# First stage of a two-layer encoder: order of the norm loads, latents, rotation tables and weight units

## The edit

The loads of `norm_mix` and `norm_ffn` stay at the start of ScalarE's program and go into `gain_rows`; the three small ones come behind the load of the root table, go into `few_rows`, and are turned between units 1 and 2. Units 4 and 5 are split ahead of `norm(0)`. The latents are made before the rotation tables. The sines stand behind `high` of unit 8, the Exp of the lambda terms behind that of unit 11, and the lambda product on TensorE between units 10 and 11.

```diff
--- before.py
+++ after.py
@@ -226,11 +226,12 @@
         oT_hi = [o_flat[0].rearrange("p (c t) -> p c t", c=KC // 2), aT_hi]
         oT_lo = [o_flat[1].rearrange("p (c t) -> p c t", c=KC // 2), aT_lo]
         gain = [sb(f"gain{i}", [P, D]) for i in range(2)]
-        gain_cols = sb("gain_cols", [P, 3 * P // KC])
+        gain_cols = sb("gain_cols", [P, 4 * P // KC])
 
 
         r_cos, r_sin = (gain[1][:, i * P:(i + 1) * P].rearrange("p (t c) -> p t c", t=TOKS) for i in range(2))
-        gain_rows = gain[1][0:GAIN_ROWS, 2 * P:3 * P]
+        gain_rows = gain[1][0:NORM_ROWS, 2 * P:3 * P]
+        few_rows = gain[1][0:GAIN_ROWS - NORM_ROWS, 3 * P:4 * P]
 
 
         ARENA = 15232
@@ -282,7 +283,7 @@
 
         assert MOE_END + TILE <= ARENA
         raw += [arena[:, a:a + TILE] for a in (0, TILE, MOE_END)]
-        spare = sb("spare", [P, 16])
+        spare = sb("spare", [P, 32])
 
         with ExitStack() as only_attention:
             def sb_attention(name, shape):
@@ -374,6 +375,7 @@
         h_ready = sem("h_ready")
         turned, tT_hi, tT_lo = sem("turned"), sem("tT_hi"), sem("tT_lo")
         x_turned, xT_hi, xT_lo = sem("x_turned"), sem("xT_hi"), sem("xT_lo")
+        few_rows_loaded = sem("few_rows_loaded")
         gain_rows_loaded, gains_turned, gains_ready = sem("gain_rows_loaded"), sem("gains_turned"), sem("gains_ready")
         r_ready = sem("r_ready")
         rotated = sem("rotated")
@@ -661,7 +663,15 @@
                                             accum_out=lat_sq[:, t, i:i + 1])
                         chain(ins)
                 sc.activation(lat_sd[:, :, :], lat_sq[:, :, :], ACT.Sqrt, bias=eps_t[:, 0:1]).then_inc(lat_sd_ready, 1)
-                high(place, range(8, 12))
+                if l == 0:
+                    high(place, [8])
+                    sc.wait_ge(angles, 1)
+                    sc.activation(sines[:, 0, :, :], angle[:, :, :], ACT.Sin)
+                    sc.activation(sines[:, 1, :, :], angle[:, :, :], ACT.Sin, scale=0.5).then_inc(sines_ready, 1)
+                high(place, range(9 if l == 0 else 8, 12))
+                if l == 0:
+                    sc.wait_ge(dots, 1)
+                    sc.activation(lam_exps[:, :, :], lam_dots[:, :, :], ACT.Exp).then_inc(lam_exp, 1)
                 sc.wait_ge(lat_turned, 2 * l + 1)
                 for c in range(2):
                     at = NORM_ROWS + 2 * l + c
@@ -746,27 +756,24 @@
                                   bank[banks[t]][:, 0:chunks * P].rearrange("p (c t) -> p c t", c=chunks),
                                   ACT.Copy).then_inc(aT_hi_ready, 1)
 
-            at = 0
-            for norm_w in (norm_mix, norm_ffn, mla_q_norm, mla_kv_norm, da_subln):
-                rows = norm_w.shape[0] * norm_w.shape[1] // P
-                sc.dma_start(gain_rows[at:at + rows, :],
+            for i, norm_w in enumerate((norm_mix, norm_ffn)):
+                sc.dma_start(gain_rows[i * DEPTH * KC:(i + 1) * DEPTH * KC, :],
                              norm_w.rearrange("l (c p) -> (l c) p", p=P)).then_inc(gain_rows_loaded, 16)
-                at += rows
             sc.wait_ge(consts, CONSTS)
             root_table()
+            at = 0
+            for norm_w in (mla_q_norm, mla_kv_norm, da_subln):
+                rows = norm_w.shape[0] * norm_w.shape[1] // P
+                sc.dma_start(few_rows[at:at + rows, :],
+                             norm_w.rearrange("l (c p) -> (l c) p", p=P)).then_inc(few_rows_loaded, 16)
+                at += rows
             sc.wait_ge(gains_ready, 1)
             turn_x(0, 0)
             high(Place(0, 0), [0], REST)
             turn_x(0, 1)
             high(Place(0, 0), range(1, 4), REST)
+            high(Place(0, 0), [4, 5])
             norm(0)
-
-            sc.wait_ge(angles, 1)
-            sc.activation(sines[:, 0, :, :], angle[:, :, :], ACT.Sin)
-            sc.activation(sines[:, 1, :, :], angle[:, :, :], ACT.Sin, scale=0.5).then_inc(sines_ready, 1)
-            sc.wait_ge(dots, 1)
-            sc.activation(lam_exps[:, :, :], lam_dots[:, :, :], ACT.Exp).then_inc(lam_exp, 1)
-            high(Place(0, 0), [4, 5])
             attention(0)
 
 
@@ -1024,24 +1031,33 @@
 
             def attention(l):
                 place = Place(UNIT0[l], TILE0[l])
-                low(place, range(AHEAD if l else RING, 8))
+                low(place, range(AHEAD if l else 7, 8))
+                ve.wait_ge(lat_sd_ready, l + 1)
+                chain(ve.reciprocal(lat_r[:, :, :], lat_sd[:, :, :]))
+                for t in range(TOKS):
+                    for i, (a, n) in enumerate(((0, Q_RANK), (Q_RANK, KV_RANK))):
+                        ins = ve.tensor_scalar(latent[:, t, a:a + n], rest[:, t, a:a + n], lat_r[:, t, i:i + 1], None, ALU.mult)
+                ins.then_inc(lat_ready, 1)
+                low(place, [8])
                 if l == 0:
                     tables()
                 scaled_tables()
                 ve.wait_ge(v_copied, 2 * l + 1)
                 for t in range(TOKS):
                     chain(rotate(k_pe[:, t, :].unsqueeze(1), rest[:, t, Q_RANK + KV_RANK:].unsqueeze(1), t, 1, ROPE // 2, DA_DIM))
-                ve.wait_ge(lat_sd_ready, l + 1)
-                chain(ve.reciprocal(lat_r[:, :, :], lat_sd[:, :, :]))
-                for t in range(TOKS):
-                    for i, (a, n) in enumerate(((0, Q_RANK), (Q_RANK, KV_RANK))):
-                        ins = ve.tensor_scalar(latent[:, t, a:a + n], rest[:, t, a:a + n], lat_r[:, t, i:i + 1], None, ALU.mult)
-                ins.then_inc(lat_ready, 1)
-                low(place, range(8, 12))
+                low(place, range(9, 12))
+                if l == 0:
+                    ve.wait_ge(lam_exp, 1)
+                    ve.tensor_tensor(lam_diff[:, :], lam_exps[:, 1, :], lam_exps[:, 0, :], ALU.subtract).then_inc(lam_ready, 1)
                 rotate_da(l, 0, q_rot, (2, 3))
                 ve.wait_ge(lat_turned, 2 * l + 2)
                 at = NORM_ROWS + Q_ROWS + l
                 ve.tensor_scalar(ckT[:, :], bank[1][:, 0:S], gain_cols[:, at:at + 1], None, ALU.mult).then_inc(ckT_ready, 1)
+                if l == 0:
+                    ve.wait_ge(lam_spread, 1)
+                    for i in range(DEPTH):
+                        ins = ve.tensor_scalar(neg_lam[:, i:i + 1], bank[7][:, 2 * P + i:2 * P + i + 1], -lambda_init(i), None, ALU.add)
+                    ins.then_inc(lam_done, 1)
                 low(place, range(12, 14))
                 rotate_da(l, 1, k_rot, (4, 5))
                 low(place, [14])
@@ -1158,18 +1174,9 @@
                             ins = ve.tensor_tensor(cos_t[:, t, a + i * n:a + (i + 1) * n], s_half, s_half, ALU.mult)
                 chain(ins)
                 chain(ve.tensor_scalar(cos_t[:, :, :], cos_t[:, :, :], -2.0, 1.0, ALU.mult, ALU.add))
-                ve.wait_ge(lam_spread, 1)
-                for l in range(DEPTH):
-                    ins = ve.tensor_scalar(neg_lam[:, l:l + 1], bank[7][:, 2 * P + l:2 * P + l + 1], -lambda_init(l), None, ALU.add)
-                ins.then_inc(lam_done, 1)
-                ve.wait_ge(lam_done, 1)
 
             ve.wait_ge(gains_turned, 1)
-            n = NORM_ROWS + Q_ROWS + KV_ROWS
-            ve.tensor_copy(gain_cols[:, 0:n], bank[7][:, 0:n])
-            for l in range(DEPTH):
-                ins = ve.tensor_scalar(gain_cols[:, n + l:n + l + 1], bank[7][:, n + l:n + l + 1], 1.0 - lambda_init(l), None, ALU.mult)
-            chain(ins)
+            chain(ve.tensor_copy(gain_cols[:, 0:NORM_ROWS], bank[7][:, 0:NORM_ROWS]))
             ve.sem_inc(gains_ready, 1)
             turn_x(0, 0)
             low(Place(0, 0), [0], REST)
@@ -1177,10 +1184,16 @@
             ve.tensor_copy(pos_row[:, :], pos_i[:, :]).then_inc(pos_ready, 1)
             turn_x(0, 1)
             low(Place(0, 0), range(1, 4), REST)
+            low(Place(0, 0), [4, 5])
             norm(0)
+            low(Place(0, 0), [6])
 
             ve.wait_ge(pos_turned, 1)
             chain(ve.tensor_copy(pos_f[:, :], bank[7][:, P:P + TOKS]))
+            n = NORM_ROWS + Q_ROWS + KV_ROWS
+            ve.tensor_copy(gain_cols[:, NORM_ROWS:n], bank[7][:, NORM_ROWS:n])
+            for l in range(DEPTH):
+                ve.tensor_scalar(gain_cols[:, n + l:n + l + 1], bank[7][:, n + l:n + l + 1], 1.0 - lambda_init(l), None, ALU.mult)
             for t in range(TOKS):
                 ins = ve.tensor_scalar(angle[:, t, :], freq[:, :], pos_f[:, t:t + 1], None, ALU.mult)
             chain(ins)
@@ -1196,9 +1209,6 @@
                 ins = ve.tensor_tensor(lam_prod[:, i, :, :], lam_vecs[:, 2 * i, :, :], lam_vecs[:, 2 * i + 1, :, :], ALU.mult)
             chain(ins)
             ve.tensor_reduce(lam_dots[:, :, :], lam_prod[:, :, :, :], AX.X, ALU.add).then_inc(dots, 1)
-            ve.wait_ge(lam_exp, 1)
-            ve.tensor_tensor(lam_diff[:, :], lam_exps[:, 1, :], lam_exps[:, 0, :], ALU.subtract).then_inc(lam_ready, 1)
-            low(Place(0, 0), [4, 5])
```

(17 more changed lines are left out.)

## What the kernel has to compute

```python
for l in range(DEPTH):
    h = rmsnorm(x, norm_mix[l])
    proj = h @ w_in[l]
    da_q, da_k, da_v, c_q, c_kv, k_rope = jnp.split(proj, IN_SPLITS, axis=-1)
    da_q = apply_rope(...)                  # cos_da, sin_da from positions
    da_k = apply_rope(...)
    lam = exp(sum(lq1 * lk1)) - exp(sum(lq2 * lk2)) + lambda_init
    o_da = rmsnorm(diff_attention(da_q, da_k, da_v, lam), da_subln[l], SUBLN_EPS) * (1.0 - lambda_init)
    q = rmsnorm(c_q, mla_q_norm[l]) @ mla_w_uq[l]       # then rope on its last columns
    kv = rmsnorm(c_kv, mla_kv_norm[l]) @ mla_w_ukv[l]
    k_pe = apply_rope(k_rope[:, :, None, :], cos_ml, sin_ml)
    o_ml = softmax_attention(q, k, v_ml, MLA_QK_DIM ** -0.5)
    x = x + concat([o_da, o_ml]) @ w_out[l]
    h = rmsnorm(x, norm_ffn[l])
    x = x + (swiglu(h, ...) if l % 2 == 0 else moe_swiglu(h, ...))   # dense, then top 2 of 8 experts
return rmsnorm(x, norm_final)
```

## The kernel as it stood

| | |
|---|---|
| median of 3 runs | 1430.29 us (1430.27 to 1432.1) |
| profiled execution, its own time | 1429.84 us |
| its span | 1428.0 us |
| TensorE (PE) busy | 1390.2 us, 97% |
| VectorE (DVE) busy | 1156.5 us, 81% |
| ScalarE (ACT) busy | 998.1 us, 70% |
| chain that ended last | PE 93%, DVE 3%, ACT 2%, issue 1% |
| mean granted TensorE clock | 0.992 of full speed |

### Its profile

One profiled execution on the slowest core, in us unless ns is written; L12 is line 12 of the kernel. 1 busy time (PEld: TensorE's weight loads), 2 busy tenths in 40 slices (PEclk: granted clock), 3 DMA queues, 4 the chain that ended last, 5 costly groups with the idle time before them and its releaser, 6 DMA issues.

```text
span 1428.0 us, 18457 instructions
## 1 busy us (share of the span) xinstructions
PE 1390.2 (97%) x6520; PEld 1153.7 (81%) x6520; DVE 1156.5 (81%) x1349; ACT 998.1 (70%) x1273; POOL 1.6 (0%) x13
## 2 busy tenths in 40 slices
PE   7889999999999999999999999999999999999997
PEld 6668788888678888888888888888888888888885
DVE  5776555457777998998899899799989979999996
ACT  6285444344666887787877787787878878877785
POOL 0000000000000000000000000000000000000000
PEclk9999999999999999999999999999999999999999
DMA  9305544464166999999799999899989989998970
GB/s 336 119 1 200 213 178 176 137 244 146 60 236 233 395 376 342 374 384 375 285 398 374 351 372 381 320 342 386 378 328 390 383 318 349 393 380 321 392 284 31
DMA packets 153424, 416.97 MB, mean 292 GB/s; under 512 B 4575, under 2 KB 9229, under 8 KB 145421
## 3 DMA queue, kind: packets, MB, share of 16 engines
q1 hardware_dynamic: 153276, 416.10, 78.1%
q10 hardware_dynamic: 80, 0.02, 0.0%
HBM read 415.05 MB, written 1.05 MB: 291 GB/s over the span
## 4 chain that ended last, share of the span: by engine, by line
PE 93%; DVE 3%; ACT 2%; issue 1%; DMA 0%; ACTq 0%; DVEq 0%
PE psum L1436 29%; PE psum L1438 29%; PE psum L1437 28%; PE psum L1653 2%; PE psum L1734 1%; PE psum L1639 1%; PE psum L1615 1%; DVE w_lo L946 1%; PE psum L1803 0%; PE psum L1802 0%; PE psum L1526 0%; ACT arena L702 0%; DVE neg_max L1077 0%; PE psum L1572 0%; PE psum L1562 0%
## 5 line engine op out<-in xcount | busy, mean ns | idle before, releaser
L946 DVE TENSOR_TENSOR w_lo<-raw,w_hi 128x1024 fp32r<-128x1024 f32 (+2 forms) x454 | 527.5, 1208 | 86.2 <-ACT w_hi L611 82.5
L611 ACT ACTIVATE w_hi<-raw 128x1024 fp32r<-128x1024 f32 (+2 forms) x454 | 461.9, 1051 | 127.2 <-PE psum L1438 124.8
L946 DVE TENSOR_TENSOR w_lo<-arena,w_hi 128x1024 fp32r<-128x1024 f32 x336 | 392.6, 1220 | 30.0 <-ACT w_hi L611 27.2
L611 ACT ACTIVATE w_hi<-arena 128x1024 fp32r<-128x1024 f32 x336 | 345.7, 1059 | 46.8 <-PE psum L1438 44.4
L1436 PE MATMUL psum<-w_hi,g_hi 128*128 128x512 f32 x928 | 367.5, 396 | 1.8 <-DVE g_hi L977 1.8
L1437 PE MATMUL psum<-w_lo,g_hi 128*128 128x512 f32 x928 | 361.4, 389 | 0.0
L1438 PE MATMUL psum<-w_hi,g_lo 128*128 128x512 f32 x896 | 349.6, 390 | 0.0
L1436 PE MATMUL psum<-w_hi,y_hi 128*128 128x512 f32 x568 | 222.3, 391 | 1.1 <-DVE y_lo L1146 1.1
L1438 PE MATMUL psum<-w_hi,y_lo 128*128 128x512 f32 x568 | 221.5, 390 | 0.0
L1437 PE MATMUL psum<-w_lo,y_hi 128*128 128x512 f32 x568 | 221.1, 389 | 0.0
L1436 PEld LDWEIGHTS psum<-w_hi,g_hi 128*128 128x128 f32 x928 | 174.8, 188 | 37.4 <-DVE g_hi L977 2.3
(11 more groups left out here) (212 smaller groups left out, 886.6 us busy)
## 6 DMA issues: line engine op xcount, KB each, us to landing
raw<-in_moe_w_gate SPq DMA_DIRECT2D x28, 2048.0 KB, 9.7
raw<-in_moe_w_up SPq DMA_DIRECT2D x28, 2048.0 KB, 10.0
arena<-in_moe_w_up SPq DMA_DIRECT2D x28, 2048.0 KB, 10.1
arena<-in_moe_w_down SPq DMA_DIRECT2D x28, 2048.0 KB, 9.5
arena<-in_moe_w_gate SPq DMA_DIRECT2D x28, 2048.0 KB, 9.6
raw<-in_moe_w_down SPq DMA_DIRECT2D x28, 2048.0 KB, 9.4
raw<-in_w_in SPq DMA_DIRECT2D x6, 2048.0 KB, 12.8
raw<-in_ffn_w_gate SPq DMA_DIRECT2D x5, 2048.0 KB, 7.6
```

Source lines behind the costliest of these rows:

```text
L611: sc.activation(dst, src, ACT.Copy).then_inc(hi_ready, 1)
L946: ve.tensor_tensor(lo, src, hi, ALU.subtract).then_inc(lo_ready, 1)
```

## Measured

About level: a run takes 0.16% less time than it did.

| | time |
|---|---|
| kernel before, 20 runs | 1432.26 us median (1428.74 to 1434.95) |
| changed kernel, 20 runs | 1429.70 us median (1427.93 to 1431.78) |
| ratio | 0.9984, 95% interval 0.9978 to 0.9990 |
| profiled execution, its own time | before 1429.84 us, changed 1429.95 us |

The change brings 0.16%, where 0.7% was predicted. The two profiled executions take the same time. So the first question for the traces is whether the first stage gained nothing, or gained and the gain was lost later.

A forecast was written before the change was run, and what follows sets the result against it. TensorE was taken to bound the kernel nearly everywhere, its first-stage idling moving all the rest. Gains of 1.2 + 1.87 + 3.42 + 0.26 + 3.2 = 9.95 us gave 1420.3 us, range 1417.5 to 1424.5.

The forecast's parts named there:

- The start: First stage: turning the norm weights no longer waits for the last of five loads, gaining 1.2 us.
- The idle 1.87 us before unit 4: PE's gap between units 3 and 4 closes with units 4 and 5 split ahead of the norm: 1.87 us.
- the 3.42 us before the latents: PE's idle time before the latents are turned goes, as they need only norm and root: 3.42 us.
- the 0.26 us before unit 8: First stage: PE's further wait on unit 8 goes, 0.26 us.
- The matmuls at half clock behind both gaps: Some 8 matmuls after each gap, 0.43 apart instead of 0.23, speed up: 1.6 us each time, 3.2 us together.
- The sum, 9.95 us: All first-stage gains: 1.2 + 1.87 + 3.42 + 0.26 + 3.2 = 9.95 us, giving 1420.3 us.
- The last step: Moved work (tables, neg_lam, rotations) finds 2 us or more of slack each time; later waits shift as a whole.
- The rival named in the prediction: Late small loads stop PE 12 us between units 1 and 2: 1433 us; slower by over 0.2% given 0.02.

## Afterwards

### Why the prediction was wrong

The main cause of the measured outcome: the new order saves 11.5 us, and two tile sizes that the same change enlarges cost 9.5 us. With the order alone, at the old sizes, the kernel took 1420.11 us against 1431.58 us of the kernel before; with the two sizes alone it took 1441.10 us. The whole change took 1429.70 us against 1432.26 us. The 95% intervals of the two differences are some 9 to 14 us for the order and 7 to 11 us for the sizes; their difference, 2.0 us, agrees with the 2.6 us measured. The loss lies in the expert stage, where TensorE was busy throughout and in two of every three products with `g_hi` and `g_lo` (the experts' tokens, which TensorE holds as stationary operand) the next product came to start 5 to 6 ns later.

Point by point:

- The start was to gain 1.2 us with two norm loads instead of five. The first transposition starts at 6.03 us instead of 7.47, 1.44 us earlier. Half of it was lost again on the way: the 16 transpositions of `x` stretch over 3.68 us instead of 1.97, and the first weight matmul starts at 11.52 instead of 12.27 us. Before unit 1 PE then idles 0.86 us; 0.64 us of that at most come from VectorE, which now reaches its wait for the rotation's frequencies before that load has landed (8.76 us after its issue). What made up for it was not in the sum: the granted clock from 10 to 25 us is 1.00 instead of 0.89, and the products of unit 0 stood 0.19 us apart instead of 0.35. Unit 1 starts at 14.88 instead of 16.16 us, 1.28 us earlier; that this is near 1.2 is luck, as a gain that was not foreseen covers two losses.
- The idle 1.87 us before unit 4, the 3.42 us before the latents and the 0.26 us before unit 8 were to close. All three did; none of those matmuls waits any more.
- The matmuls at half clock behind both gaps were to go, 3.2 us. They did: in the kernel before, matmuls 0.43 us apart, the lower level of 1.2 GHz, stood behind the idle times of 1.87 and 3.42 us, and the granted clock was 0.66 from 25 to 30 us and from 42 to 47 us; in the changed kernel it is 1.00 in the like stretches, and its idle 0.86 us brought no lower level either. In the Trainium skill, the page "TensorE: Matmul & The Clock Gate", section "What's actually happening", says that the clock gate's default is the lower level and activity releases it; the trace agrees, with 0.43 us between matmuls behind each gap and 0.23 us without one.
- The sum, 9.95 us. The first product of the latents starts 10.23 us earlier. This part held to 3%, and the order alone, with the tile sizes left as they were, took 1420.11 us where 1420.3 us were predicted. How close these two times are is partly luck: the forecast started from the median of three runs, 1430.29 us, and the kernel before took 1431.58 us beside that run.
- The last step was that the moved work finds slack and the later waits shift as a whole, so that the 9.95 us reach the end. This is the step that failed. It looked for later waits and took the speed of every later matmul as given. In the expert stage there was no new wait: PE is 100% busy at full clock from 450 us on, and its matmuls are further apart. Of the three products of each pair of weights, the time from the start of `w_lo,g_hi` to the next start rose from 227.3 to 232.6 ns and that from the start of `w_hi,g_lo` from 227.7 to 233.9 ns. With some 900 of each, 11.5 ns make about 10 us; in the two traces the changed kernel was 8.7 us ahead where the experts begin and 0.3 us behind at the end, 9.0 us lost. The prediction did not speak of the lines that enlarge `gain_cols` from 48 to 64 columns and `spare` from 16 to 32. They move `g_lo` by 128 bytes against `g_hi` and the weights; the cost of that stood at nothing in the sum and measured 9.5 us.
- That this is the cause is shown from four sides: the old sizes under the new order bring the spacing and the time back (1420.11 us); the new sizes under the old order slow both (1441.10 us); `g_lo` and its neighbour `pick` moved alone slow them just as much (1443.25 us against 1431.31); and the whole change with `g_lo` moved on to 256 bytes is fast (1420.84 us).
- A smaller part of the one profiled pair may be chance, which no run settles: in the router's stage (400 to 450 us) the granted clock was 0.93 before and 0.90 in the changed kernel, and the lead of the changed kernel fell there from 10.2 to 8.7 us. The order alone had 0.97 there, the change with `g_lo` moved on to 256 bytes 0.90, and both took 1420 to 1421 us. The 20 runs of the kernel before spread from 1428.7 to 1435.0 us, so a pair of traces can't judge 2 us.

The rival named in the prediction, that the small loads issued late hold up TensorE between units 1 and 2, did not occur: in the chain of waits it went from the last product of unit 1 at 17.19 us to the small transposition at 17.37 us without an idle time.

### What to carry to other kernels

A change that enlarges or adds any tile moves all tiles allocated behind it, and where TensorE is busy throughout, such a move can cost nearly as much as a schedule gains (9.5 of 11.5 us here). Compare the mean spacing of the same matmuls in the two traces, stage by stage, before looking for waits, and compare operand addresses; then time the order and the sizes apart. Here the cure is free: 40 columns of `gain_cols` are used and the old 48 suffice.

### What the runs showed of the hardware

The pace of float32r matmuls of 128x512 with weight loads between them depends on how the stationary operands lie against the other operands. With `g_lo` a multiple of 256 bytes from where `g_hi`, `w_hi` and `w_lo` lie, the starts are 227 ns apart (displacements of 0 and 256 bytes); at 128 bytes they are 232 and 234 ns, at 64 bytes 229 and 236 ns. Only three displacements off zero were measured, so a period of 256 bytes is what they fit and not more than that. Moving every tile by 128 bytes changed nothing, so the address at which `g_lo` was slow is not slow by itself.

Which partner matters, `g_hi` as the stationary operand before and after it or the weights that stream past, was not separated, as no run moved either of them alone. The traces point at `g_hi`. The two spacings that grew are those at which the stationary operand changes between `g_hi` and `g_lo`. Behind `w_hi,g_lo` and behind `w_hi,g_hi` the same two tiles are read, `w_hi` streams past while `g_hi` is loaded, yet with `g_lo` 128 bytes off the first took 233.9 ns and the second kept its median of 227. And the load of `g_hi` that follows `g_lo` took 192 ns instead of 188 in each of the three kernels with `g_lo` 128 bytes off.

In the Trainium skill, the page "TensorE: Matmul & The Clock Gate", section "Step-by-step: what each phase is for", says that TensorE has two independent read ports of SBUF, so that loading the next weights takes no bandwidth from the running matmul. If the weights that stream past were the partner, that would not hold for these products; if `g_hi` is, it may stand. With nothing but `g_lo` and `pick` moved the kernel took 12 us more of 1431, and no run here decides between the two.
